# A mixture-of-experts decoder layer: where the g2 gain is multiplied in, and how the combine stage adds its rows

## The edit

g2 is loaded in the expert stage and multiplied in when the two halves of the down product leave PSUM, both on DVE. The copy of the transposed tokens moves from DVE to ACT, behind silu; ACT no longer empties bank 4. In the combine DVE adds both weighted rows straight to x1 with two scalar-tensor-tensor operations; the product with g2, the separate weighting on ACT, `Y1` and the clearing of the sum are gone. The additions run two tiles ahead of the output product, the scaling of the sum of squares one tile ahead and behind the additions, and there are six sets of buffers in place of four.

```diff
         def expert_vector(e):
-            def xt(i):
...
-                e.tensor_copy(out=XTt[i % 2][:, :, :].rearrange("p c t -> p (c t)"),
-                              in_=bank_bf(0)[:, 0:1024]).then_inc(sem("xt_made"), 1)
...
-            xt(0)
             act(0)
-            xt(1)
+            e.wait_ge(sem("g2_landed"), 16)
             for i in range(NSTEP):
...
                 if i + 1 < NSTEP:
                     act(i + 1)
-                if i + 2 < NSTEP:
-                    xt(i + 2)
-                e.wait_ge(sem("down_summed"), 2 * i + 2)
...
-                e.tensor_copy(out=YO[i % NYO][:, 512:1024], in_=banks[5][:, :]).then_inc(sem("y_b_copied"), 1)
+                for hf in range(2):
+                    hs = slice(hf * 512, (hf + 1) * 512)
+                    e.wait_ge(sem("down_summed"), 2 * i + 1 + hf)
...
+                    e.tensor_tensor(out=YO[i % NYO][:, hs], in0=banks[4 + hf][:, :], in1=G2C[:, hs],
+                                    op=ALU.mult).then_inc(sem("y_a_copied" if hf == 0 else "y_b_copied"), 1)
         def expert_scalar(e):
+            def xt(i):
...
+                e.activation(out=XTt[i % 2][:, :, :].rearrange("p c t -> p (c t)"), in_=bank_bf(0)[:, 0:1024],
+                             func=AF.Copy).then_inc(sem("xt_made"), 1)
+            xt(0)
             silu(0)
+            xt(1)
             for i in range(NSTEP):
                 if i + 1 < NSTEP:
                     silu(i + 1)
-                e.wait_ge(sem("down_summed"), 2 * i + 1)
...
-                e.activation(out=YO[i % NYO][:, 0:512], in_=banks[4][:, :], func=AF.Copy).then_inc(sem("y_a_copied"), 1)
+                if i + 2 < NSTEP:
+                    xt(i + 2)
         def expert_sync(e):
+            e.dma_start(out=G2C[:, :], in_=g2s_d[:, :]).then_inc(sem("g2_landed"), 16)
...
-        NCB = 4
+        NCB = 6
         def combine_vector(e):
             def part_a(t):
-                e.wait_ge(sem("y1_weighted"), t + 1)
-                e.scalar_tensor_tensor(out=Y1[p][:, :], in0=G2B[p][:, :], scalar=W12[:, 1, t:t + 1], in1=Y1[p][:, :],
...
-                e.tensor_tensor(out=Y1[p][:, :], in0=Y1[p][:, :], in1=G2C[:, :], op=ALU.mult).then_inc(sem("y_added"), 1)
...
-                e.tensor_tensor(out=X1[p][:, :], in0=X1[p][:, :], in1=Y1[p][:, :], op=ALU.add).then_inc(sem("y_added"), 1)
...
-                e.memset(ST3[:, o:o + 1], 0.0).then_inc(sem("ssq3_cleared"), 1)
+                e.scalar_tensor_tensor(out=X1[p][:, :], in0=G1[p][:, :], scalar=W12[:, 0, t:t + 1], in1=X1[p][:, :],
+                                       op0=ALU.mult, op1=ALU.add).then_inc(sem("y_added"), 1)
+                e.wait_ge(sem("y_added"), 2 * t + 1)
...
+                e.scalar_tensor_tensor(out=X1[p][:, :], in0=G2B[p][:, :], scalar=W12[:, 1, t:t + 1], in1=X1[p][:, :],
...
+
+            def mean_square(t):
+                o = (t % 2) * 3
                 e.wait_ge(sem("x2_squared"), t + 1)
...
             part_a(0)
+            part_a(1)
+            mean_square(0)
             for t in range(NBLK):
+                if t + 2 < NBLK:
+                    part_a(t + 2)
                 if t + 1 < NBLK:
-                    part_a(t + 1)
+                    mean_square(t + 1)
```

More of the change, by code:

```diff
@@ L1393, in build_nc @@
         YO = [sB(f"yo{i}", [128, 1024], BF16) for i in range(NYO)]
+        G2C = sB("g2c", [128, 1024], F32)
         NSTEP = NB
@@ L1489, in expert_vector @@
         def expert_vector(e):
-            def xt(i):
-                e.wait_ge(sem("xg_transposed"), i + 1)
-                if i >= 2:
-                    e.wait_ge(sem("gate_up_summed"), i - 1)
-                e.tensor_copy(out=XTt[i % 2][:, :, :].rearrange("p c t -> p (c t)"),
-                              in_=bank_bf(0)[:, 0:1024]).then_inc(sem("xt_made"), 1)
             def act(i):
@@ L1515, in expert_vector @@
                     act(i + 1)
-                if i + 2 < NSTEP:
-                    xt(i + 2)
-                e.wait_ge(sem("down_summed"), 2 * i + 2)
-                if i >= NYO:
-                    e.wait_ge(sem("y_stored%d" % (i % NYO)), 16 * (i // NYO))
-                e.tensor_copy(out=YO[i % NYO][:, 512:1024], in_=banks[5][:, :]).then_inc(sem("y_b_copied"), 1)
+                for hf in range(2):
+                    hs = slice(hf * 512, (hf + 1) * 512)
+                    e.wait_ge(sem("down_summed"), 2 * i + 1 + hf)
+                    if i >= NYO and hf == 0:
+                        e.wait_ge(sem("y_stored%d" % (i % NYO)), 16 * (i // NYO))
+                    e.tensor_tensor(out=YO[i % NYO][:, hs], in0=banks[4 + hf][:, :], in1=G2C[:, hs],
+                                    op=ALU.mult).then_inc(sem("y_a_copied" if hf == 0 else "y_b_copied"), 1)
         def expert_scalar(e):
@@ L1529, in silu @@
                              func=AF.Silu).then_inc(sem("gate_silu"), 1)
+            def xt(i):
+                e.wait_ge(sem("xg_transposed"), i + 1)
+                if i >= 2:
+                    e.wait_ge(sem("gate_up_summed"), i - 1)
+                e.activation(out=XTt[i % 2][:, :, :].rearrange("p c t -> p (c t)"), in_=bank_bf(0)[:, 0:1024],
+                             func=AF.Copy).then_inc(sem("xt_made"), 1)
+            xt(0)
             silu(0)
+            xt(1)
             for i in range(NSTEP):
@@ L1565, in build_nc @@
         FG = sC("fgt", [128, 1024], F32)
-        NCB = 4
-        Y1 = [sC(f"y1{i}", [128, 1024], F32) for i in range(NCB)]
+        NCB = 6
         Y2 = [sC(f"y2{i}", [128, 1024], F32) for i in range(NCB)]
@@ L1572, in build_nc @@
         ST3 = sC("st3", [128, 8], F32)
-        G2C = sC("g2c", [128, 1024], F32)
         def combine_gpsimd(e):
@@ L1580, in loads @@
                 if t >= NCB:
-                    e.wait_ge(sem("y1_weighted"), t - NCB + 1)
+                    e.wait_ge(sem("y_added"), 2 * (t - NCB) + 1)
                 e.indirect_dma_start(out=G1[p][:, :], out_offset=None, in_=ys_d[:, :],
@@ L1585, in loads @@
                 if t >= NCB:
-                    e.wait_ge(sem("y_added"), 3 * (t - NCB) + 1)
+                    e.wait_ge(sem("y_added"), 2 * (t - NCB) + 2)
                 e.indirect_dma_start(out=G2B[p][:, :], out_offset=None, in_=ys_d[:, :],
@@ L1631, in combine_vector @@
             part_a(0)
+            part_a(1)
+            mean_square(0)
             for t in range(NBLK):
+                if t + 2 < NBLK:
+                    part_a(t + 2)
                 if t + 1 < NBLK:
-                    part_a(t + 1)
+                    mean_square(t + 1)
+                if t == 0:
+                    e.wait_ge(sem("rows_c_landed"), 16)
                 p, o = t % NCB, (t % 2) * 3
@@ L1642, in combine_scalar @@
                 p, o = t % NCB, (t % 2) * 3
[L1643 to L1648, removed]
+                e.wait_ge(sem("y_added"), 2 * t + 2)
+                if t >= 2:
+                    e.wait_ge(sem("mean_square_3"), t - 1)
                 if t >= NCB:
@@ L1654, in combine_sync @@
             e.dma_start(out=FG[:, :], in_=fg_d[:, :]).then_inc(sem("rows_c_landed"), 16)
-            e.dma_start(out=G2C[:, :], in_=g2s_d[:, :]).then_inc(sem("rows_c_landed"), 16)
             def load(t):
@@ L1671, in combine_sync @@
             for p in range(NCB):
-                e.wait_ge(sem("out_stored%d" % p), 16 * NBLK // NCB)
+                e.wait_ge(sem("out_stored%d" % p), 16 * len(range(p, NBLK, NCB)))
         with nc.Block() as blk:
```

13 lines of the change are left out of this document (3 added, 10 removed).

## The program it belongs to

```python
x = x + g1 * (merged @ w_o)                      # x1 in the kernel
h = rms_norm(x, norm2_g) * (1.0 + sc2) + sh2
x = x + g2 * hierarchical_moe(h, ...)            # 32 experts, 2 per token
return rms_norm(x, final_g)

# in hierarchical_moe: rows sorted by expert, in blocks of 128
yr  = (silu(xb @ w_gate[e]) * (xb @ w_up[e])) @ w_down[e]     # per block
out = segment_sum(yr * row_w, row_tok)           # each token: two rows, two weights
```

## Baseline

| | us |
|---|---|
| median of 3 runs | 2570.68 (2556.46 to 2584.14) |
| the profiled execution, its own time | 2537.94 |
| its span, core 1 (the slowest; cores 2510.4 to 2536.4) | 2536.4 |
| PE busy in the span | 1653.8 (65%) |
| DVE busy | 1192.6 (47%) |
| POOL busy | 959.1 (38%) |
| ACT busy | 572.9 (23%) |

### Profiler output for the unedited kernel

The page is one execution under the profiler, slowest core; times in us unless marked ns, Lnnn a source line. Parts: engine busy times, 40 slices in busy tenths (PEclk is TensorE's granted clock), DMA queues, the critical chain, the costliest instruction groups (busy, mean ns, idle before and its releaser), DMA issues. The chain is left out here.

```text
span 2536.4 us, 31489 instructions; the slowest of 8 cores (2510.4 to 2536.4 us)
## 1 busy us (share of the span) xinstructions
PE 1653.8 (65%) x9247; PEld 837.6 (33%) x9247; DVE 1192.6 (47%) x2181; ACT 572.9 (23%) x1271; POOL 959.1 (38%) x884
## 2 busy tenths in 40 slices
PE   1308767886978869788598720268999999992000
PEld 0104344442534425344254320124444444440000
DVE  6773634535545355454455560013333333334776
ACT  0003314214142141421413100001111111112332
POOL 1202333333524335133252407624444444433554
PEclk9758988887889889888889855579999999996555
DMA  9977895694866949679577500598978675774665
GB/s 190 175 158 104 122 137 111 123 146 107 135 123 125 135 115 135 118 118 134 128 117 131 114 21 2 163 287 245 272 231 249 220 233 179 233 266 174 231 233 189
DMA packets 98682, 407.73 MB, mean 161 GB/s; under 512 B 30483, under 2 KB 31187, under 8 KB 85716
## 3 DMA queue, kind: packets, MB, share of 16 engines
q0 software_dynamic: 53648, 278.69, 53.4%
q1 hardware_dynamic: 44868, 127.02, 15.9%
HBM read 649.88 MB, written 168.46 MB: 323 GB/s over the span
## 5 line engine op out<-in xcount | busy, mean ns | idle before, releaser
L446 PE MATMUL bank<-ht,win 128*128 128x512 bf16 x1600 | 432.5, 423 | 17.6 <-DVE ut L718 17.6
L1448 PE MATMUL bank<-wgu,xtt 128*128 128x512 bf16 x768 | 300.4, 391 | 77.5 <-DVE xtt L1494 40.0
L1450 PE MATMUL bank<-wgu,xtt 128*128 128x512 bf16 x768 | 300.4, 391 | 0.0
L1081 POOL TENSOR_TENSOR pn<-sx,small 128x1024 bf16<-128x1024 f32 (+1 forms) x64 | 119.3, 1864 | 441.9 <-DVE small L786 351.2
L446 PEld LDWEIGHTS bank<-ht,win 128*128 128x128 bf16 x1600 | 162.1, 107 | 231.4 <-issue 106.6
L1423 POOL DMA_INDIRECT wd<-wdnb,idxw x96 | 94.8, 987 | 310.7 <-PE bank L1472 298.0
L1502 DVE TENSOR_TENSOR act<-sg,bank 128x512 bf16<-128x512 f32 x96 | 66.1, 688 | 261.8 <-ACT sg L1528 261.8
L1472 PE MATMUL bank<-wd,actt 128*128 128x512 bf16 x768 | 181.4, 379 | 1.0 <-DVE actt L1512 1.0
L1528 ACT ACTIVATE sg<-bank 128x512 f32<-128x512 f32 x96 | 57.4, 598 | 473.8 <-PE bank L1450 473.8
L964 ACT ACTIVATE sx<-sx,small 128x256 f32<-128x256 f32 (+1 forms) x256 | 125.9, 493 | 136.7 <-DVE small L774 136.6
L1448 PEld LDWEIGHTS bank<-wgu,xtt 128*128 128x128 bf16 x768 | 76.7, 100 | 194.6 <-issue 130.1
(11 more groups left out here) (216 smaller groups left out, 3013.4 us busy)
## 6 DMA issues: line engine op xcount, KB each, us to landing
wgub<-w_gu POOLq DMA_DIRECT2D x32, 2048.0 KB, 22.8
xr<-x SPq DMA_DIRECT2D x64, 512.0 KB, 9.8
wdnb<-w_dn POOLq DMA_DIRECT2D x32, 1024.0 KB, 30.2
yss<-yo SPq DMA_DIRECT2D x96, 256.0 KB, 6.3
x1s<-xr SPq DMA_DIRECT2D x32, 512.0 KB, 21.2
x<-x1s SPq DMA_DIRECT2D x32, 512.0 KB, 4.1
out<-y SPq DMA_DIRECT2D x32, 512.0 KB, 2.9
wad<-w_ada POOLq DMA_DIRECT2D x24, 512.0 KB, 20.2
```

What stands on the lines that cost most here:

```text
L446: mm = e.matmul(out=bk[:, :], lhsT=WIN[:, kc, col:col + 128], rhs=HT[:, kc, :], start=(kc == 0), stop=(kc == 7))
L1081: e.tensor_tensor(out=PN[t % 2][:, :, lo:256], in0=SX[t % 2][:, :, lo:256], in1=bc(rec4.unsqueeze(2), [128, 4, 256 - lo]), op=ALU.mult).th ...
L1448: e.matmul(out=banks[gb_][:, :], lhsT=XTt[i % 2][:, c, :], rhs=WGU[lane][:, 0, c, :], start=(c == 0), stop=(c == 7))
L1450: mm = e.matmul(out=banks[ub_][:, :], lhsT=XTt[i % 2][:, c, :], rhs=WGU[lane][:, 1, c, :], start=(c == 0), stop=(c == 7))
```

## Measured

| | before | changed |
|---|---|---|
| median of 4 runs, us | 2577.41 (2556.46 to 2625.38) | 2485.8 (2452.87 to 2595.98) |
| the profiled execution, its own time | 2537.94 | 2452.87 |
| its span, slowest core | 2536.4 (core 1) | 2451.3 (core 7) |

A forecast was written before the change was run, and what follows sets the result against it. TensorE was taken to bound the expert stage, VectorE the combine, with transfers limiting combine next. -30 (expert) + 1.6 (g2 row) - 71 (combine) = -99 us: 2471 against the 2570.68 median; 8 in 10 from 2434 to 2516.

The forecast's parts named there:

- The combine's new limit: Combine stage: transfers become the limit at 320 GB/s per core, 50.9 MB in 159 us, stage 71 us shorter.
- The period of 4.9 us a tile: Combine stage: time per tile when 1.573 MB a tile moves at 320 GB/s, half of two neighbours' 641.
- the 4.7 to 5.1 that the prediction named as its sign: Combine stage: output product starts 4.7 to 5.1 us apart would show transfers as limit, share over 0.95.
- VectorE's 3.97 us a tile and GpSimd behind it: Combine stage: VectorE's own work costs 3.97 us a tile, 127 us for 32; GpSimd follows at about 4 us.
- The rival in which GpSimd waits for a whole VectorE operation each time: Combine stage: GpSimd takes 7.1 us a tile, so the stage gets no shorter; 2552 us, chance 0.05.
- Depth: Combine stage: six buffers ask for five tiles ahead, some 15 us, so landing time stays covered; no price given.
- The expert stage: Expert stage: token copy on ScalarE ends TensorE's wait; -30 us after weight waits, ends -5 and -50.
- The gain per step: Expert stage: ScalarE's token copy lets TensorE resume 0.46 us sooner, 39 us over 85 waits.
- The share given back to transfers: Expert stage: a quarter of the token-copy gain is lost to weight waits, leaving -30 us.
- The 1.6 us for the g2 row: Start of SyncE's queue: loading the 0.5 MB g2 row first at 320 GB/s adds 1.6 us.
- That transfers are hidden: Combine stage rival: neighbours' tiles fill each other's gaps and VectorE sets 3.97 us a tile; 2448 us, chance 0.13.
- The rival of a slow token copy: Expert stage: every step pays ScalarE copy time beyond 1.52 us; at 2.6 us +33, 2604 us, chance 0.03.

## Review

### Why the prediction came out as it did

**The combine's new limit** held. The transfer engines are full and a pair of neighbours moves 640 to 644 GB/s where the prediction took 641; the stretch is 164.2 where 71 us off 234.7 are 163.7. Halving x1's load shows that bytes are the cause, not only a neighbour of it. The period of 4.9 us a tile describes the part with full engines, where it is 5.15 us on core 7 and 5.05 on core 1, at or just above the upper end of the 4.7 to 5.1 that the prediction named as its sign. It does not describe the whole stage, whose mean is 4.55: five tiles are asked for before the first output, and near the end core 7 has up to 414 GB/s while its neighbour has little left to move. The total over 50.9 MB had both in it. The nearness of 70.5 to 71 is therefore partly luck: core 7 got more than 320 GB/s near its end, and its engines were no longer full for the last 17 us or so (0.36 from 2436 us), where the prediction had 11 us behind the last loaded tile.

**VectorE's 3.97 us a tile and GpSimd behind it** held: 3.91 where no transfer is late, at the start of the changed kernel's stage and with fewer bytes. The rival in which GpSimd waits for a whole VectorE operation each time is out. The statement that a gather waits no longer than 0.5 us was a reading of a few rows and is wrong, 0.81 here (1.81 less 1.00), but nothing hangs on it.

**Depth** was called covered. With six buffers it is: the engines are full. A load of x1 lands 15.3 us after its issue there (median of core 7; it was 5.9 on that core before), but much of that is standing behind what was asked for earlier, as it lands after 6.2 us with four buffers. With four, the engines stand at 0.86 and 26 us are lost. The prediction gave this term no price, and it was worth more than a third of the gain.

**The expert stage** came to its total in part by luck. The gain per step was put at 0.46 us and is 0.62. The failed step is where ScalarE's copy starts and ends: the prediction let it begin when silu's time was over and last 1.06; it begins 0.11 sooner, takes 1.02, and TensorE resumes at the pace of its matmuls, 0.16 before their modelled end. The share given back to transfers was put at a quarter. The two kernels with weights loaded once say 55 us without late transfers, against 27 to 43 with them, so it is between a fifth and a half; in the profile that the forecast was compared with it is a half, which cancels the error in the step. The place of it was only partly right too: of the 63 us on core 7, 28.9 are waits for token rows. The 1.6 us for the g2 row are too small to be seen: 639.0 us without it and 640.8 with it, on the same chip.

**The far rivals.** That transfers are hidden is refuted for this kernel by the full engines, though with half of x1's load the stage comes to its number, 3.94 us a tile in the mean. The rival of a slow token copy was priced at one for one beyond its cover; doubled it costs 73 of 107 us, still as much as the whole combine gain, so the place was the right one to look at.

**The rate and the port.** With all cores busy 316 to 326 GB/s were measured on each in the steady stage. The Trainium skill's HBM Reference (Specifications) gives an effective 358 GB/s for each of two cores that share HBM; the prediction's estimate from it was a gain of 87 us in the combine, and 70.5 were measured. The measurement decides. The lengthened gathers and powers, 1.81 and 1.40 us here, agree with the rule of the shared port in the Trainium skill (SBUF — State Buffer, Who interferes with whom). They cost nothing that shows: VectorE still has an output every 3.91 us where no transfer is late, and GpSimd has one boundary between VectorE's long operations for each of its own.

### What to carry to other kernels

When an engine is taken off the path, the next limit can be read from a moment in which it already held: here a few microseconds at the start of the stage in which two neighbours filled their transfer engines at once. Prefetch depth and look-ahead need a price of their own: without one more tile of look-ahead 29 of the 70 us were lost here, without two more buffers 26. A gain on TensorE in a stage near its transfer limit may not arrive whole: here a half to four fifths of it did.

### What the runs showed that was not expected

A core's transfers speed up when its neighbour slackens, near the end of the stage as at its start in the earlier trace rows. The same 4 us near the end of the changed kernel, core 6 and then core 7:

```profile
2426.00:2430.00 4.00, 0.00 (x0) 0.00 (x0) 3.83 (x5) 1.15 (x2) 1.40 (x1) 0.50 0.53 215
```

```profile
2426.00:2430.00 4.00, 0.00 (x0) 0.00 (x0) 3.79 (x5) 1.15 (x2) 3.03 (x2) 0.50 1.03 414
```

While core 6 needs 215 GB/s, core 7 has 414, against 316 in the steady stage. So the spread of the cores' starts may decide a part of the last core's time; no run here tests it. And under full engines the two kinds of transfer no longer fare alike: a load of x1 from SyncE, 512 KB, lands after 15.3 us and a gather of GpSimd, half as large, after 8.8 and 9.4, where it was 5.9 against 6.4 and 5.3 on the same core before; VectorE's steady waits are nearly all for x1. With four buffers, where x1 lands after 6.2 us, they are mostly for the gathers. The transfers issued in the changed kernel's combine stage, core 7 (the last column is the median time from issue to landing):

```profile
x<-x1s SPq DMA_DIRECT2D x32, 512.0 KB, 15.3
...
g<-yss,dest POOLq DMA_INDIRECT x32, 8.8
g2b<-yss,dest POOLq DMA_INDIRECT x32, 9.4
```
